# A stick-breaking attention layer on 8 cores: which engine multiplies beta by the scanned products

## The chip, the cores and the metric

The kernel runs on the 8 cores of one Trainium2 chip. Each core has a TensorE (matmuls, PE in the profile, with its weight loads as PEld), a VectorE (DVE), a ScalarE (ACT), a GpSimd (POOL) and a SyncE (SP) that issues its DMAs. The engines run their own instruction streams and meet at semaphores. Cores 0 to 3 are one die, 4 to 7 the other. The metric is the time on the device of the slowest core, in microseconds (us).

## The reference, cut to what matters

One decoder layer over 1024 tokens of width 1024: a mixer of two halves (a chunked spatial gate, and stick-breaking attention with 8 heads of 64), a cross-attention over 256 memory tokens, and a squared-ReLU MLP. The change touches the attention:

```
z        = q . k / sqrt(64)
A[t, s]  = sigmoid(z[t, s]) * prod over s < j < t of (1 - sigmoid(z[t, j]))     (0 where s >= t)
out[t]   = sum over s of A[t, s] * v[s]
```

The reference does the product in log space. The kernel does it directly: beta = sigmoid(z), m = sigmoid(-z), a running product of m from the right along s, and then beta times that product, moved by one place.

## The kernel before, in words

Every core takes 128 of the 1024 query tokens and computes the keys and values of all tokens that it needs by itself; nothing is exchanged between cores. All fp32 matmuls are done in three passes on a high and a low part: ScalarE rounds a tile to its high part (`split_hi`, L313 and L314), VectorE subtracts to get the low part (`split_lo`, L318 and L319, for weights `w_lo`, L349), and TensorE does hi.hi, hi.lo and lo.hi (L1125 to L1127). So each 1 MB unit of weights passes SP (load), ScalarE, VectorE and TensorE, and its place in memory is loaded again once TensorE has used it. L1131 is the line of all transposes, L1261 that of A times the values.

Every engine's stream is an order written out by hand. In the attention it runs over the heads h = 0 to 7:

- TensorE: transpose beta of head h (`turn_a(h)`, which waits for `weighed` of h and for the low part of the head before), `attend(h-1)`, the logits of head h+3, and a filler: the memory keys `mem_keys(f)` of the later cross-attention or the gate's `mix`. The fillers share PSUM bank 3: `mem_keys(f)` for f = 1 to 3 waits until VectorE has written the low part of `mem_keys(f-1)` (`mem_keys_lo`, in the profile mem_keys_T, L318). The load of weight unit 13 waits for `mem_keys(3)` to have used the first half of unit 10, which lies in the same place; `mem_keys(4)` needs unit 13.
- ScalarE: memory keys hi, A hi of head h (a_T, L313), then the two sigmoids of head h+2: one_minus_beta (L585) and beta (L591), then some weights.
- VectorE: memory keys lo, A lo of head h (a_T, L318), some weights' low parts, and the scan of head h+2 over one_minus_beta (L893). It runs in place, from the last column to the first.
- GpSimd: waits for the scan and for beta, multiplies beta by the scanned tile (L469, 128x1023 fp32, both inputs and the output in SBUF), and signals `weighed`. Between and behind these products it does the small rstd steps (L460, L461), whose results VectorE waits for.

`attend(7)` ends the stage: SP waits for it before it loads the weights of the output product's second half, into memory that the values had held. After that come the output product, the cross-attention and the MLP, all of the same making.

Of the kernel before, what the change touches and what calls it, by code (L numbers as in the profile page):

```python
# [22 lines left out]
P = 128  # L23
D = 1024
SEQ = 1024
# [6 lines left out]
HEADS = 8  # L32
HD = 64
N_MEM = 256
MB = N_MEM // P
# [89 lines left out]
def build(nc, first, x_later, x_rows, x_own, mem_t, mem_rows, weights, small, w_spatial, v_gain, final_gain, y):  # L125
# [3 lines left out]
    def at(name, shape, dtype, kb):  # L129
        return nc.alloc_sbuf_tensor_at(name, shape, dtype, offset=base + int(kb * KB))  # L130
# [32 lines left out]
    BETA = [at(f"beta{i}", [P, SEQ], F32, 64 + 4 * i) for i in range(3)]  # L163
    M = [at(f"one_minus_beta{i}", [P, SEQ], F32, 76 + 4 * i) for i in range(2)]
# [60 lines left out]
    def stat(n):  # L225
        st_at[0] += n
        return ST[:, st_at[0] - n:st_at[0]]

    SS, RS, NEGH = stat(TB), stat(TB), stat(TB)
    SSM, RSM = stat(MB), stat(MB)  # L230
    SGV, RGV, SA, RA = (stat(GROUPS) for _ in range(4))
# [12 lines left out]
    def sem(name):  # L244
        return nc.alloc_semaphore(name)
# [20 lines left out]
    u_gelu, gv_gelu, gv_sq, gv_summed, gv_gained, gv_scaled, vn_hi, vn_lo = (  # L266
        sem(n) for n in ("u_gelu", "gv_gelu", "gv_sq", "gv_summed", "gv_gained", "gv_scaled", "vn_hi", "vn_lo"))
    wsp_masked, wt_turned, wt_hi, wt_lo = (sem(n) for n in ("wsp_masked", "wt_turned", "wt_hi", "wt_lo"))
    mix_done, gated, a_sq, a_summed, a_scaled = (sem(n) for n in ("mix_done", "gated", "ga_sq", "ga_summed", "ga_scaled"))
    m_summed, m_hi, m_lo = (sem("mem_" + n) for n in ("summed", "hi", "lo"))  # L270

    kv2_done, kv2_hi, kv2_lo = (sem("kv2_" + n) for n in ("done", "hi", "lo"))
    z_done, sig, scanned, weighed, t_done, at_hi, at_lo, pv_done, o_done = (
        sem(n) for n in ("z_done", "sig", "scanned", "weighed", "t_done", "at_hi", "at_lo", "pv_done", "o_done"))
# [97 lines left out]
    with block:  # L372
# [63 lines left out]
        @block.gpsimd  # L436
        def _(pool):
            pool.memset(ident[:, :], 0.0).then_inc(made, 1)
            pool.memset(NEGH, -0.5).then_inc(made, 1)
            pool.memset(neg_raw[:, :], 0.0).then_inc(made, 1)  # L440
            pool.wait_ge(made, 3)
            pool.affine_select(out=ident[:, :], in_=ident[:, :], compare_op=ALU.not_equal, fill=1.0, base=0,
                               pattern=[[-1, P]], channel_multiplier=1).then_inc(made, 1)
            pool.affine_select(out=neg_raw[:, :], in_=neg_raw[:, :], compare_op=ALU.is_gt, fill=NEG, base=0,
                               pattern=[[-1, P]], channel_multiplier=1).then_inc(made, 1)

            means = [0]

            def step(instruction):

                instruction.then_inc(mean, 1)
                means[0] += 1
                pool.wait_ge(mean, means[0])

            def rstd(out, sums, width, before, count):

                pool.wait_ge(before, count)
                step(pool.tensor_scalar(out, sums, 1.0 / width, EPS, ALU.mult, ALU.add))  # L460
                pool.tensor_tensor(out, out, NEGH[:, 0:out.shape[1]], ALU.pow).then_inc(rstd_made, 1)  # L461

            rstd(RS, SS, D, x_summed, TB)

            def weigh(h):

                pool.wait_ge(scanned, h + 1)
                pool.wait_ge(sig, 2 * h + 2)
                pool.tensor_tensor(BETA[h % 3][:, 0:SEQ - 1], BETA[h % 3][:, 0:SEQ - 1], M[h % 2][:, 1:SEQ], ALU.mult).then_inc(weighed, 1)  # L469

            pool.wait_ge(wsp_in, 16)
            pool.affine_select(out=WSP[:, :, :], in_=WSP[:, :, :], compare_op=ALU.is_ge, fill=0.0, base=0,
                               pattern=[[0, GROUPS], [-1, P]], channel_multiplier=1).then_inc(wsp_masked, 1)
            for h in range(HEADS):
                weigh(h)
                if h == 0:
                    rstd(RSM, SSM, D, m_summed, MB)
                if h == 1:
                    rstd(RGV, SGV, P, gv_summed, 1)
            rstd(RO[:, 0:4], SO[:, 0:4], HD, o_summed, 1)  # L480
            rstd(RA, SA, P, a_summed, 1)
            rstd(RO[:, 4:8], SO[:, 4:8], HD, o_summed, 2)

            def row_rstd(r, n):

                pool.wait_ge(r.squared, 1)
                step(pool.tensor_scalar(HR[n], HSUM[n][:, 0:1], 1.0 / D, EPS, ALU.mult, ALU.add))
                pool.wait_ge(r.squared, 2)
                step(pool.tensor_scalar(HR[n], HSUM[n][:, 1:2], 1.0 / D, HR[n], ALU.mult, ALU.add))
                pool.tensor_tensor(HR[n], HR[n], NEGH[:, 0:1], ALU.pow).then_inc(rstd_made, 1)  # L490

            row_rstd(r1, 0)
            row_rstd(r2, 1)
            pool.wait_ge(rstd_made, RSTD_H2)
            pool.tensor_tensor(HR_SQ, HR[1], HR[1], ALU.mult).then_inc(hidden_scale, 1)
            row_rstd(r3, 2)
# [321 lines left out]
        def _(dve):  # L818
# [70 lines left out]
            def scan(h):  # L889

                dve.wait_ge(sig, 2 * h + 1)
                m = M[h % 2][:, ::-1]
                nc.vector.tensor_tensor_scan(m, m, m, 1.0, ALU.mult, ALU.bypass).then_inc(scanned, 1)  # L893

            def a_lo(h):
                for b in range(2):
                    dve.wait_ge(at_hi, 2 * h + b + 1)
                    split_lo(A_T[h % 2][:, 1, halves[b]], PS[:, b, :], A_T[h % 2][:, 0, halves[b]]).then_inc(at_lo, 1)
# [15 lines left out]
            def group_scale(tile, r, n, rstd, done):  # L914
                dve.wait_ge(rstd_made, rstd)
                v = tile.rearrange("p (g d) -> p g d", g=n)
                nc.vector.tensor_tensor(v, v, wide(r, tile.shape[1] // n), ALU.mult).then_inc(done, 1)

            scan(0)
            scan(1)  # L920
            values_lo(6)
            for k in range(KC):
# [27 lines left out]
            for h in range(HEADS):  # L950
# [16 lines left out]
                if h + 2 < HEADS:  # L967
                    scan(h + 2)
# [618 lines left out]
```

## Time and profile before

| | |
|---|---|
| median of 2 runs | 349.99 us (349.76 to 350.23) |
| profiled execution | 349.43 us, its span 347.0 us on the slowest core (core 5) |
| PE busy | 328.9 us, 95% of the span |
| DVE busy | 255.3 us, 74%, 289 instructions |
| ACT busy | 236.6 us, 68% |
| POOL busy | 33.4 us, 10%, 40 instructions |
| attention stage on core 5 | about 105 to 176 us of the span |

How to read it: times in the views are from the start of the span. The time on the device is 2.4 us more than the span. Busy shares are means over the whole span; in the attention VectorE has far more to do than its 74% tells, and a busy PE is not the same as a PE that nobody holds up. An instruction's duration and the distance to the next start are different things: on VectorE an instruction that waits for nothing starts some 0.08 us before the one ahead of it ends.

### The profile page before, as it was taken

How to read it: one execution, taken by the hardware profiler on the slowest of the kernel's cores; microseconds unless marked ns; L12 is line 12 of the kernel's file. 1: busy time of each engine (PE TensorE's matmuls, PEld its weight loads, DVE VectorE, ACT ScalarE, POOL GpSimd, SP SyncE). 2: the span in 40 equal slices, each digit the busy share in tenths (PEclk: the TensorE clock that was granted, in tenths of full speed). 3: DMA queues.
4: the chain of work that ended last, by engine and by line, in shares of the span. 5: the costliest groups of instructions: out<-in, count | busy, mean ns of one | idle time of the engine just before them, and what ended most of it. 6: DMA issues, size and time to landing. Idle time of an engine off the chain costs nothing.

```text
span 347.0 us, 4542 instructions; the slowest of 8 cores (340.8 to 347.0 us)
## 1 busy us (share of the span) xinstructions
PE 328.9 (95%) x1774; PEld 282.3 (81%) x1774; DVE 255.3 (74%) x289; ACT 236.6 (68%) x324; POOL 33.4 (10%) x40
## 2 busy tenths in 40 slices
PE   6999999998899999989998999999979999999992
PEld 5888888887688899979987888997758888888881
DVE  1765207996937888788947888869849977888763
ACT  4768635848746867495626598687879887777742
POOL 1000020000000652425010010000220000000001
PEclk9999999999999999998999999999998999999998
DMA  7999806308474130673069869859999999999901
GB/s 190 317 304 327 314 19 229 122 0 247 169 268 165 60 121 2 193 230 125 1 196 340 297 186 302 312 178 279 292 351 331 342 348 347 343 338 353 377 3 60
DMA packets 12404, 77.90 MB, mean 224 GB/s; under 512 B 1504, under 2 KB 1504, under 8 KB 3936
## 3 DMA queue, kind: packets, MB, share of 16 engines
q1 hardware_dynamic: 12240, 77.60, 67.1%
q8 instruction: 14, 0.23, 0.3%
q10 hardware_dynamic: 144, 0.02, 0.1%
q14 instruction: 6, 0.05, 0.1%
HBM read 77.09 MB, written 0.52 MB: 224 GB/s over the span
## 4 chain that ended last, share of the span: by engine, by line
PE 72%; DVE 14%; DMA 6%; ACT 5%; issue 2%; POOLq 0%; POOL 0%; DVEq 0%; ACTq 0%
PE ps L1125 21%; PE ps L1127 20%; PE ps L1126 20%; DVE w_lo L349 6%; DMA w_raw<-weights 5%; PE ps L1131 4%; DVE keys_T L318 3%; PE ps L1261 3%; DVE keys_scaled L847 1%; DMA gains_and_bias<-small 1%; ACT w_hi L313 1%; PE ps L1201 1%; PE ps L1202 1%; DVE q_T_lo L318 1%; DVE a_T L318 1%
## 5 line engine op out<-in xcount | busy, mean ns | idle before, releaser
L349 DVE TENSOR_TENSOR w_lo<-w_raw,w_hi 128x1024 fp32r<-128x1024 f32 (+1 forms) x88 | 135.5, 1575 | 28.9 <-ACT w_hi L313 28.8
L313 ACT ACTIVATE w_hi<-w_raw 128x1024 fp32r<-128x1024 f32 (+1 forms) x88 | 113.3, 1333 | 18.7 <-DMA w_raw<-weights 18.6
L1125 PE MATMUL ps<-w_hi,h_T 128*128 128x512 f32 x80 | 33.0, 412 | 2.7 <-DVE w_lo L349 2.2
L1125 PE MATMUL ps<-w_hi,xT_hi 128*128 128x512 f32 x80 | 31.6, 395 | 1.2 <-DVE w_lo L349 1.2
L1126 PE MATMUL ps<-w_lo,h_T 128*128 128x512 f32 x80 | 31.8, 398 | 0.0
L1127 PE MATMUL ps<-w_hi,h_T 128*128 128x512 f32 x80 | 31.8, 397 | 0.0
L1127 PE MATMUL ps<-w_hi,xT_lo 128*128 128x512 f32 x80 | 31.2, 390 | 0.0
L1126 PE MATMUL ps<-w_lo,xT_hi 128*128 128x512 f32 x80 | 31.2, 390 | 0.0
L1125 PE MATMUL ps<-w_hi,ff_hidden_T 128*128 128x512 f32 x64 | 25.0, 391 | 0.0
L1127 PE MATMUL ps<-w_hi,ff_hidden_T 128*128 128x512 f32 x64 | 24.9, 390 | 0.0
L1126 PE MATMUL ps<-w_lo,ff_hidden_T 128*128 128x512 f32 x64 | 24.9, 389 | 0.0
L1126 PE MATMUL ps<-xT_lo,w_hi 128*128 128x512 f32 x60 | 23.4, 389 | 0.0
L1125 PE MATMUL ps<-xT_hi,w_hi 128*128 128x512 f32 x60 | 23.4, 389 | 0.0
L1127 PE MATMUL ps<-xT_hi,w_lo 128*128 128x512 f32 x60 | 23.3, 389 | 0.0
L1125 PE MATMUL ps<-memT_hi,w_hi 128*128 128x256 f32 x64 | 19.0, 297 | 2.2 <-DVE w_lo L349 2.2
L1125 PEld LDWEIGHTS ps<-w_hi,h_T 128*128 128x128 f32 x80 | 15.4, 193 | 6.4 <-issue 2.6
L893 DVE TENSOR_TENSOR_SCAN one_minus_beta<-one_minus_beta 128x1024 f32<-128x1024 f32 x8 | 18.2, 2283 | 2.4 <-ACT one_minus_beta L585 2.2
L313 ACT ACTIVATE keys_T<-keys_scaled 64x512 fp32r<-64x512 f32 x16 | 10.1, 631 | 13.1 <-DVE keys_scaled L847 13.0
L469 POOL TENSOR_TENSOR beta<-beta,one_minus_beta 128x1023 f32<-128x1023 f32 x8 | 16.5, 2065 | 24.9 <-DVE one_minus_beta L893 24.9
L1125 PEld LDWEIGHTS ps<-w_hi,xT_hi 128*128 128x128 f32 x80 | 15.0, 188 | 4.6 <-issue 1.6
L1125 PE MATMUL ps<-w_hi,memT_hi 128*128 128x256 f32 x64 | 18.5, 289 | 0.0
L1127 PE MATMUL ps<-memT_hi,w_lo 128*128 128x256 f32 x64 | 18.4, 287 | 0.0
(212 smaller groups left out, 724.9 us busy)
## 6 DMA issues: line engine op xcount, KB each, us to landing
w_raw<-weights SPq DMA_DIRECT2D x58, 1024.0 KB, 11.0
x_rows<-x_rows SPq DMA_DIRECT2D x4, 1024.0 KB, 20.4
x_and_key_weights<-first SPq DMA_DIRECT2D x7, 512.0 KB, 9.8
x_later<-x_later SPq DMA_DIRECT2D x4, 512.0 KB, 16.7
w_raw_A<-weights SPq DMA_DIRECT2D x1, 1024.0 KB, 5.9
w_raw_B<-weights SPq DMA_DIRECT2D x1, 1024.0 KB, 10.3
memT<-mem_t SPq DMA_DIRECT2D x1, 1024.0 KB, 6.0
mem_rows<-mem_rows SPq DMA_DIRECT2D x1, 1024.0 KB, 7.0
```

The lines of the kernel that those rows point to most:

```text
L313: return nc.scalar.activation(out, src, ACT.Copy)
L318: return nc.vector.tensor_tensor(out, src, f32(hi), ALU.subtract)
L349: dve.tensor_tensor(piece(W_LO, u, j), raw_piece(u, j), f32(piece(W_HI, u, j)), ALU.subtract).then_inc(w_lo, 1)
L469: pool.tensor_tensor(BETA[h % 3][:, 0:SEQ - 1], BETA[h % 3][:, 0:SEQ - 1], M[h % 2][:, 1:SEQ], ALU.mult).then_inc(weighed, 1)
L847: nc.vector.tensor_tensor(KS[:, i % 2, :], PS[:, i, :] if half else K_RAW[:, i, :], R[:, halves[half]], ALU.mult).then_inc(k_scaled, 1)
L893: nc.vector.tensor_tensor_scan(m, m, m, 1.0, ALU.mult, ALU.bypass).then_inc(scanned, 1)
L1125: mm(out, s_hi, m_hi, start=first, stop=False)
L1126: mm(out, s_hi, m_lo, start=False, stop=False)
L1127: return mm(out, s_lo, m_hi, start=False, stop=last)
L1131: last = nc.tensor.transpose(PS[:, bank, tok(q)], chunk(k), ident[:, :])
L1201: mm(out, Q_HI[:, odd, f, :], KT[:, f, odd, halves[half]], start=True, stop=False)
L1261: last = mm(PS[:, 2, tok(h % 4)], A_T[h % 2][:, part, tok(tb)], V[:, tb, h, :], start=tb == 0 and part == 0, stop=tb == TB - 1 and part == 1)
```

## The change

The eight products go from GpSimd to VectorE, each right behind its scan. VectorE then waits for beta (`sig`, 2h+2) and for its own scan (`scanned`, h+1), and signals `weighed` itself. GpSimd keeps the mask of the spatial weights and the rstd steps, in the same order among themselves.

```diff
@@ gpsimd @@
-            def weigh(h):
-
-                pool.wait_ge(scanned, h + 1)
-                pool.wait_ge(sig, 2 * h + 2)
-                pool.tensor_tensor(BETA[h % 3][:, 0:SEQ - 1], BETA[h % 3][:, 0:SEQ - 1], M[h % 2][:, 1:SEQ], ALU.mult).then_inc(weighed, 1)
-
             pool.wait_ge(wsp_in, 16)
             pool.affine_select(out=WSP[:, :, :], ...).then_inc(wsp_masked, 1)
-            for h in range(HEADS):
-                weigh(h)
-                if h == 0:
-                    rstd(RSM, SSM, D, m_summed, MB)
-                if h == 1:
-                    rstd(RGV, SGV, P, gv_summed, 1)
+            rstd(RSM, SSM, D, m_summed, MB)
+            rstd(RGV, SGV, P, gv_summed, 1)
             rstd(RO[:, 0:4], SO[:, 0:4], HD, o_summed, 1)
@@ vector, scan(h) @@
                 nc.vector.tensor_tensor_scan(m, m, m, 1.0, ALU.mult, ALU.bypass).then_inc(scanned, 1)
+                dve.wait_ge(sig, 2 * h + 2)
+                dve.wait_ge(scanned, h + 1)
+                nc.vector.tensor_tensor(BETA[h % 3][:, 0:SEQ - 1], BETA[h % 3][:, 0:SEQ - 1], M[h % 2][:, 1:SEQ], ALU.mult).then_inc(weighed, 1)
```

VectorE from the weight piece ahead of the scan of head 3 to the scan of head 4, before. The rows named one_minus_beta are the scans, mem_keys_T is `mem_keys_lo`, a_T is A's low part:

```order
L349 TENSOR_TENSOR w_lo_62<-w_raw_72,w_hi_52 128x1024
L893 SCALAR_TENSOR_TENSOR one_minus_beta_94<-one_minus_beta_94 128x1024
L318 TENSOR_TENSOR mem_keys_T<-ps,mem_keys_T 128x256
L318 TENSOR_TENSOR a_T_95<-ps,a_T_95 128x512 x2
L349 TENSOR_TENSOR w_lo_62<-w_raw_72,w_hi_52 128x1024
L893 SCALAR_TENSOR_TENSOR one_minus_beta_93<-one_minus_beta_93 128x1024
```

The same stretch with the change:

```order
L349 TENSOR_TENSOR w_lo_62<-w_raw_72,w_hi_52 128x1024
L883 SCALAR_TENSOR_TENSOR one_minus_beta_94<-one_minus_beta_94 128x1024
L886 TENSOR_TENSOR beta_90<-beta_90,one_minus_beta_94 128x1023
L318 TENSOR_TENSOR mem_keys_T<-ps,mem_keys_T 128x256
L318 TENSOR_TENSOR a_T_95<-ps,a_T_95 128x512 x2
L349 TENSOR_TENSOR w_lo_62<-w_raw_72,w_hi_52 128x1024
L883 SCALAR_TENSOR_TENSOR one_minus_beta_93<-one_minus_beta_93 128x1024
L886 TENSOR_TENSOR beta_91<-beta_91,one_minus_beta_93 128x1023
```

Each scan is followed by a product of 1023 columns, and what stood behind the scan, here the memory keys' low part, now stands behind the product too.

GpSimd around its first products; - is before, + with the change:

```order
 L461 TENSOR_TENSOR row_stats<-row_stats 128x8
-L472 AFFINE_SELECT w_spatial_masked<-w_spatial_masked 128x512
-L469 TENSOR_TENSOR beta_90<-beta_90,one_minus_beta_93 128x1023
+L466 AFFINE_SELECT w_spatial_masked<-w_spatial_masked 128x512
 L460 TENSOR_SCALAR row_stats<-row_stats 128x2
 L461 TENSOR_TENSOR row_stats<-row_stats 128x2
-L469 TENSOR_TENSOR beta_91<-beta_91,one_minus_beta_94 128x1023
-L460 TENSOR_SCALAR row_stats<-row_stats 128x4
-L461 TENSOR_TENSOR row_stats<-row_stats 128x4
-L469 TENSOR_TENSOR beta_92<-beta_92,one_minus_beta_93 128x1023
```

The rstd steps that stood behind a product on GpSimd now wait only for their sums.

## Rows read from the trace of the kernel before

**Rows 1.** Spans of cores: from the first to the last instruction, granted clock.
```profile
core 0: 346.0 us, clock 0.993
core 4: 340.8 us, clock 0.998
core 5: 347.0 us, clock 0.987
```

**Rows 2.** Chain of waits, core 5: start us, length us, what.
```profile
139.49 7.31 DMA w_raw<-weights
...
154.80 1.99 DVE w_lo L349
...
156.83 0.55 PE ps L1125
```

**Rows 3.** Chain of waits, core 5, from the stage's end.
```profile
175.75 9.91 DMA w_raw<-weights
```

**Rows 4.** Timeline, VectorE, core 5: start, length, instruction, idle before.
```profile
133.77 2.28 DVE L893 TENSOR_TENSOR_SCAN one_minus_beta<-one_minus_beta 128x1024 f32<-128x1024 f32 x1
135.97 0.40 DVE L318 TENSOR_TENSOR mem_keys_T<-ps,mem_keys_T 128x256 fp32r<-128x256 f32 x1
...
137.48 1.73 DVE L349 TENSOR_TENSOR w_lo<-w_raw,w_hi 128x1024 fp32r<-128x1024 f32 x1
...
142.06 1.29 DVE L318 TENSOR_TENSOR a_T<-ps,a_T 128x512 fp32r<-128x512 f32 x2 [0.29 <-ACT a_T L313]
143.47 2.29 DVE L893 TENSOR_TENSOR_SCAN one_minus_beta<-one_minus_beta 128x1024 f32<-128x1024 f32 x1
148.40 1.29 DVE L318 TENSOR_TENSOR a_T<-ps,a_T 128x512 fp32r<-128x512 f32 x2 [2.63 <-ACT a_T L313]
...
150.20 1.22 DVE L349 TENSOR_TENSOR w_lo<-w_raw,w_hi 128x1024 fp32r<-128x1024 f32 x1
151.33 2.29 DVE L893 TENSOR_TENSOR_SCAN one_minus_beta<-one_minus_beta 128x1024 f32<-128x1024 f32 x1
...
154.71 2.07 DVE L349 TENSOR_TENSOR w_lo<-w_raw,w_hi 128x1024 fp32r<-128x1024 f32 x1
```

**Rows 5.** The page's costliest groups: count, busy us, mean ns, idle before.
```profile
L469 POOL TENSOR_TENSOR beta<-beta,one_minus_beta 128x1023 f32<-128x1023 f32 x8 | 16.5, 2065 | 24.9 <-DVE one_minus_beta L893 24.9
```

**Rows 6.** Timeline, VectorE, core 5: a product and a step that waits for it.
```profile
214.32 0.42 DVE L1036 TENSOR_TENSOR scores_scaled<-ps,mem_rstd_rows 128x256 f32<-128x256 f32 x1
214.77 0.42 DVE L1038 TENSOR_REDUCE row_stats<-scores_scaled 128x1 f32<-128x256 f32 x1
```

**Rows 7.** Timeline, GpSimd, core 5.
```profile
153.70 2.00 POOL L469 TENSOR_TENSOR beta<-beta,one_minus_beta 128x1023 f32<-128x1023 f32 x1 [5.86 <-DVE one_minus_beta L893]
```

**Rows 8.** Timeline, ScalarE, core 5, after head 2's scan.
```profile
127.94 0.63 ACT L313 ACTIVATE gate_v_norm<-gate_v 128x512 fp32r<-128x512 f32 x1 [2.02 <-DVE gate_v L917]
```

**Rows 9.** Timeline, TensorE, core 5, the start of mem_keys(3).
```profile
137.81 0.33 PE L1125 MATMUL ps<-memT_hi,w_hi 128*128 128x256 f32 x1
```

**Rows 10.** Chain of waits, core 0, behind head 7's scan.
```profile
159.25 2.00 POOL beta L469
161.61 1.01 POOL row_stats L461
...
164.25 0.69 DVE u_gated L917
...
169.93 0.41 PE ps L1131 x2
```

**Rows 11.** Timeline, VectorE, core 0: the gate's sum of squares.
```profile
161.63 0.67 DVE L912 TENSOR_REDUCE row_stats<-gate_squares 128x4 f32<-128x512 f32 x1
```

**Rows 12.** Timeline, VectorE, core 4: A's low part of head 4.
```profile
146.00 1.29 DVE L318 TENSOR_TENSOR a_T<-ps,a_T 128x512 fp32r<-128x512 f32 x2 [0.64 <-ACT a_T L313]
```

**Rows 13.** Core 5: window, us, busy (count) of PE, PEld, DVE, ACT, POOL, clock, DMA, GB/s.
```profile
153.00:160.00 7.00, 4.78 (x29) 4.57 (x28) 7.00 (x10) 3.27 (x5) 2.94 (x2) 0.78 0.89 280
```

**Rows 14.** The same window of core 0.
```profile
153.00:160.00 7.00, 4.78 (x43) 4.57 (x41) 7.00 (x9) 3.95 (x6) 2.75 (x2) 1.00 0.92 305
```

## The prediction

> **What bounds the kernel now.** I read the cores first: core 5 ends last at 347.0 us, core 0 at 346.0, while core 4, the neighbour of core 5 in numbering, is done at 340.8 [rows 1]. The profiled execution took 349.43 us on the device, 2.4 over core 5's span; the median of the runs shown is 349.99, 0.56 more. The sum is made against 347.0 and carried to the median at the end.
>
> Then the chain of waits of core 5 in the attention. Before 139.5 it is TensorE alone. At 139.49 it turns to the load of a weight unit (number 13), which begins as soon as `mem_keys(3)` has used the first half of unit 10 and lands 7.31 us later. From there it runs through ScalarE to VectorE, and ends with a `w_lo` from 154.80 to 156.79; TensorE, which had nothing to do in between, goes on at 156.83 [rows 2]. So in this stretch **the end is set by VectorE's order and by one load**, not by TensorE. The chain's next turn away from TensorE is at 175.75: the load that waits for `attend(7)`, 9.91 us long [rows 3]. Whatever moves `attend(7)` moves that load, the second half of the output product and all that is behind it; nothing in the later stages waits for a clock of its own, so a delay at 175.75 goes through to the end.
>
> Third, the timeline of VectorE from 133.77 (scan of head 3) to 156.78 (end of that `w_lo`), to see how much room it has: a pause of 0.29 ahead of 142.06 and one of 2.63 ahead of 148.40, both waiting for ScalarE, and 0.12 between the end of a_T at 143.35 and the scan at 143.47 [rows 4]. An instruction behind a pause also loses the 0.08 or so by which neighbours overlap, so the room is 0.29 + 2.63 + 0.12 + 3 x 0.08 = 3.3 us.
>
> GpSimd's products: eight of 2.07 us, and it had waited 24.9 us for the scans ahead of them [rows 5]. They are behind nobody; the question is who waits for them.
>
> **What is removed.** TensorE needs a product at the transposes of its head. In core 5's stage TensorE has no pause other than the one that ends at 156.83, so seven or eight products end before they are wanted and their removal gives nothing there. Two other things go. (1) While GpSimd multiplies, a VectorE instruction with both inputs in SBUF does not run: the `w_lo` at 154.71 took 2.07 and ended 1.08 after the product of 153.70 to 155.70, and the one at 137.48, which a product meets in the same way, took 1.73 [rows 4, 7]. Undisturbed, the same instruction takes 1.22, at 150.20 [rows 4]. That gives back 0.51 + 0.85 = 1.36 us of VectorE's time between 133.77 and 156.78. (2) On core 0 the chain goes behind head 7's scan through the product (159.25 to 161.25) and two rstds, 1.37 for the first (to 162.62), to `u_gated` at 164.25 and from there to a transpose at 169.93 [rows 10]. I come back to this.
>
> **What is added.** Eight products on VectorE. No row shows one. The nearest is `w_lo` at 150.20: two fp32 inputs and an output in SBUF, 1024 columns, 1.22 us, with 1.13 to the next start [rows 4]. The product also waits for its own scan; a step that waits for the one ahead started 214.77 - 214.32 - 0.42 = 0.03 after its end [rows 6], where an unbound one starts 0.09 before (150.20 + 1.22 - 151.33). So a product moves what is behind it by 0.12 + 1.13 = **1.25 us**; the bounds are half of it (0.6, as if two columns went per step, for which no row of this form speaks) and GpSimd's own 2.07. I take 1.25. The wait for beta costs nothing: ScalarE makes beta in the 1.05 us behind one_minus_beta, the scan lasts 2.28.
>
> The Trainium skill, page "VectorE: DVE Perf Modes", section "The DRAIN you can't avoid", has a rule on that wait: by its measurement a semaphore between VectorE instructions costs nothing extra. The row says 0.12 each. By the page the five products counted below would come to 0.6 us less.
>
> **Who pays, in order of time.** Heads 0 and 1: their products fall ahead of 119.98, where VectorE had been waiting for ScalarE and, at the memory's low parts, for GpSimd; nothing moves. Head 2: VectorE's gate scaling stands right behind its scan and ScalarE waits for it (2.02 us ahead of 127.94) [rows 8]. ScalarE's sigmoids of head 3 are behind that, so they and the scan of head 3 start 1.24 later, at 135.01.
>
> Head 3: product behind the scan, so `mem_keys_lo(2)`, which ended at 135.97 + 0.40 = 136.37, ends at 136.37 + 1.24 + 1.25 = 138.86. TensorE wants it at 137.81 [rows 9]. This is the **new wait**: about 1.0 us. Queued behind it on TensorE are `mem_keys(3)`, the next transposes and, through its use of unit 10, the load of unit 13, which now starts near 140.5 and lands near 147.8.
>
> Heads 3 to 6 on VectorE: from the scan of head 3 to the `w_lo` that TensorE waits for there are four products. The balance: +1.24 (late start) + 4 x 1.25 - 1.36 (no longer held by GpSimd) - 3.3 (the room, all used up) = **+1.6 us**. The load alone would ask for +1.0, plus the product of head 6 (1.25) less 0.85: +1.4. Both agree closely and the later one counts: TensorE goes on at 158.4 instead of 156.83.
>
> Head 7 and the rest, core 5: its TensorE was slow for a while behind the pause that ends at 156.83, granted clock 0.78 over 153 to 160, which is the level of 1.2 GHz for a part of it [rows 13]. So the eighth product falls beside TensorE's own work, and `attend(7)` moves by the same 1.6. On core 0, whose TensorE kept its clock (1.00) [rows 14], the chain is the one of [rows 10]: the scan of head 7 is 1.6 late, a product of 1.25 comes ahead of the gate's sum, and that sum (it ended at 162.30 [rows 11]) no longer queues behind a product and another rstd: 164.25 - 162.30 = 1.95 becomes 1.4. That is 1.6 + 1.25 - 0.55 = **2.3 us**, and since TensorE waited at 169.93 it goes through. Core 0 ends at 346.0 + 2.3 = 348.3, core 5 at 347.0 + 1.6 = 348.6.
>
> Cores like core 4 pay more: its unit 13 had come early, its pause ahead of a_T was 0.64 instead of 2.63 [rows 12], so 2.0 less room: +3.6 us there, and as on core 0 up to 0.7 more. It ends near 345 and still is not last.
>
> Sum: 348.6 + 2.4 = 351.0 against the profiled 349.43; against the median, 349.99 + 1.6 = **351.6 us**.
>
> **Rivals.**
> A, not slower: the products fit into VectorE's room. It turns on one place: `mem_keys_lo(2)` had 137.81 - 136.37 = 1.44 us to spare and two products come ahead of it, so at 0.72 us or less each TensorE does not wait there. At 0.6 each the later balance is 5 x 0.6 - 1.36 - 3.3, under zero, and the load decides: 0.6 - 0.85, about -0.3; 349.7 to 350.0. For it: VectorE's room and what GpSimd held up. Against: the 1.22 of `w_lo` for the same amount of data. The Trainium skill, page "GPSIMD Engine Reference", section "Engine selection", would have such a product on VectorE and calls GpSimd about twice as slow with two inputs; the trace has 2.07 against 1.22, but the rule prices the product and not what is queued behind it. If the product's latency alone counted, only the one at 159.25 on core 0 would give something, 0.8 us: 349.2.
>
> B, the clock too: the two pauses of TensorE (1.0 at 137.8, 2.5 instead of 2.2 at 156) bring the slow level where it kept the high one. Price: core 5 restarted 156.83 and core 0 at 157.02, yet core 5's `attend(7)` ended at 175.72 and core 0's at 174.95; so a slow spell costs about 1 us. For each new one 1 us: 352.6 to 353.5. For it: core 5 showed it. Against: core 0 had as long a pause in the same place (busy 4.78 of 7 us, as core 5) and stayed at 1.00 [rows 13, 14].
>
> C, the loads collide: core 4 reached its output weights 3.0 us before core 5; with the change both of a pair are held by VectorE, and the lead shrinks to about 1 us. If they share the way to memory, core 5's 9.91 us load grows, by at most what separated the best and the worst (7.31 for one unit alone against 9.91): 2.6, up to 354.2. It could also shorten it by 1, since the early core no longer gets ahead with the next units.
>
> D, the change does nothing measurable in any part: the order of instructions shows eight products on VectorE, so only by A.
>
> **How the numbers follow.** Forecast 0.60 with its own range 350.9 to 352.4 (the product 1.13 to 1.3, runs scattered by 0.25), A 0.13 at 349.2 to 350.0, B 0.13, C 0.14. A range from 350.0 to 353.5 holds the forecast, most of B, half of C and the edge of A, about 0.8. A measurement here can tell 2%, 7 us, from no change. None of the cases reaches that: within 2% 0.96, slower by more 0.03 (B and C together with a third wait), faster by more 0.01.
>
> **What would show it.** Right: in the attention eight products of about 1.22 us, each 0.03 behind its scan; a pause of TensorE of about 1 us at the start of `mem_keys(3)`, with VectorE's memory keys named; VectorE without a pause over 0.2 us from 135 to 158; all instructions of `w_lo` at 1.22; the pause at `mem_keys(4)` ending near 158.4; `attend(7)` near 177.3 on core 5 and core 0; cores 1, 3, 4 and 7 later by 3 us or more, so closer to the others. Wrong: a product far from 1.22; no pause at `mem_keys(3)`; a later stage in which the delay shrinks or grows by over half a us; or a core of the early group that ends last.

## The result and the profile after

The changed kernel is slower by a little: 352.81 us median of all 11 runs (351.3 and up) against 350.2 of 10 of the kernel before. Both kernels have runs in which a die is disturbed and 12 to 25 us are lost, and the ratio, here and below, leaves them out. It is **1.0061, 95% interval 1.0043 to 1.0079**, about 2.1 us. By the 2% that count as a difference it is "same". The forecast was 351.6, +1.6.

The profiled execution took 352.94 us. Its cores end at 346.9, 349.1, 346.1, **351.2**, 345.2, 347.7, 346.0 and 349.4: the last is now core 3, which had ended early in the execution before (341.7). Which cores are early differs from one execution of the kernel before to the next (core 0 ended between 339.9 and 348.2), so it is the spread that can be compared: 340.8 to 347.0 before, 345.2 to 351.2 with the change.

VectorE on core 3 with the change, from its timeline (start, length, instruction):

```profile
108.82 2.29 DVE L883 TENSOR_TENSOR_SCAN one_minus_beta<-one_minus_beta 128x1024 f32<-128x1024 f32 x1 [2.21 <-ACT one_minus_beta L575]
111.22 1.23 DVE L886 TENSOR_TENSOR beta<-beta,one_minus_beta 128x1023 f32<-128x1023 f32 x1
112.36 2.28 DVE L883 TENSOR_TENSOR_SCAN one_minus_beta<-one_minus_beta 128x1024 f32<-128x1024 f32 x1
...
135.63 2.28 DVE L883 TENSOR_TENSOR_SCAN one_minus_beta<-one_minus_beta 128x1024 f32<-128x1024 f32 x1
138.02 1.23 DVE L886 TENSOR_TENSOR beta<-beta,one_minus_beta 128x1023 f32<-128x1023 f32 x1
139.16 0.42 DVE L318 TENSOR_TENSOR mem_keys_T<-ps,mem_keys_T 128x256 fp32r<-128x256 f32 x1
...
158.07 1.22 DVE L349 TENSOR_TENSOR w_lo<-w_raw,w_hi 128x1024 fp32r<-128x1024 f32 x1
```

The product lasts 1.23 us, as its nearest row did [rows 4]. But it starts 0.11 behind the end of its scan (111.22 - 108.82 - 2.29), so what follows is moved by (112.36 - 108.82) - 2.20 = 1.34 us, not 1.25; 2.20 is the distance that a scan alone had (135.97 - 133.77 in [rows 4]). The last line is the low part that `mem_keys(4)` waits for. It takes 1.22 instead of 2.07 [rows 4] and ends at 159.29.

To compare cores and kernels I count from the start of each core's first scan, up to which nothing is changed. The **low part's end** comes on core 3 at 159.29 - 108.82 = 50.47. In the kernel before it came between 46.76 (cores 1, 3, 4 and 7) and 48.47 (core 5), as the load of unit 13 was early or late. With the change all eight cores have 50.45 to 50.47: neither the load nor the clock has a say here any more. From 134.49 on VectorE works without a pause, in its own order; ahead of that it still waits for ScalarE (1.38 us for w_hi), whose work hangs in turn on VectorE's scaled gate.

Who waits on core 3 with the change, from 120 to 180 us (engine, line waited for: total, times, longest):

```profile
PE ps L1118 <- DVE w_lo L349: 2.7, 1, 2.7
PE ps L1254 <- DVE mem_rstd_rows L965: 1.4, 1, 1.4
```

The first is the known pause in `mem_keys(4)`, 2.74 instead of 2.2. The second is new, and it is not the one that was forecast. TensorE's timeline of core 3:

```profile
127.83 1.03 PE L1124 MATMUL ps<-identity,beta 128*128 128x128 f32 x8
130.25 1.42 PE L1254 MATMUL ps<-values,a_T 128*128 128x128 f32 x11 [1.39 <-DVE mem_rstd_rows L965]
```

`attend(0)` writes PSUM bank 2 and waits until VectorE has copied the memory rstds out of it; that copy stands three places behind the scan of head 2. At `mem_keys(3)`, where the pause was forecast, TensorE is by now so late that it finds the low part ready.

Behind the low part the cores part again. Cores 5 and 3 with the change, busy time by window (columns as in rows 13):

```profile
162.00:180.00 18.00, 16.60 (x135) 16.04 (x135) 16.49 (x31) 9.86 (x19) 2.56 (x4) 1.00 0.14 46
```

```profile
162.00:180.00 18.00, 18.00 (x131) 18.00 (x129) 14.65 (x28) 10.56 (x20) 2.56 (x4) 0.81 0.01 2
```

On core 5 (first) TensorE runs at 1.00 and waits 1.4 us for VectorE; on core 3 it has a granted clock of 0.81, so for over a third of this window the level of 1.2 GHz, and is busy throughout. VectorE's reduction behind `attend(7)` starts 69.4 us behind the first scan on the four cores at or near full clock (0, 4, 5, 6), 71.0 on cores 1, 2 and 7, and 72.2 on core 3. In the kernel before it was 64.8 to 67.4. Where the clock stayed full, the distance from the low part's end to this point was 18.0 us before (66.38 - 48.38 on core 0) and is 18.97 with the change (69.42 - 50.45), so product 7 adds 1.0 there.

The chain of waits of core 5 and of core 3 behind that (start, length, what), core 5 first:

```profile
161.38 1.22 DVE beta L886
...
166.12 1.17 POOL row_stats L461
167.31 0.69 DVE u_gated L910
...
178.40 11.39 DMA w_raw<-weights
```

```profile
181.41 12.87 DMA w_raw<-weights
```

The gate's sum now needs one rstd of GpSimd and no product: the chain of [rows 10] has lost its 2.00 us on GpSimd, and has 1.34 on VectorE in its place. The load behind `attend(7)` is longer than before, 11.4 and 12.9 against 9.9 [rows 3].

### The profile page after: what moved, and what is told of

It is laid out like the page before. It is cut to its first block, busy times and chain, and to the rows that moved or that the text cites. A ratio compares the mean times of both kernels' runs of the same rounds, so it can differ in the third digit from the quotient of the medians.

```text
span 351.2 us, 4542 instructions; the slowest of 8 cores (345.2 to 351.2 us)
## 1 busy us (share of the span) xinstructions
PE 330.7 (94%) x1774; PEld 283.7 (81%) x1774; DVE 261.6 (74%) x297; ACT 237.0 (67%) x324; POOL 16.8 (5%) x32
## 4 chain that ended last, share of the span: by engine, by line
PE 67%; DVE 19%; ACT 6%; DMA 5%; issue 2%; POOLq 0%; SPq 0%; POOL 0%; DVEq 0%; ACTq 0%
PE ps L1118 20%; PE ps L1120 19%; PE ps L1119 19%; DVE w_lo L349 6%; DMA w_raw<-weights 4%; PE ps L1124 3%; DVE one_minus_beta L883 3%; DVE keys_T L318 3%; PE ps L1254 2%; DVE beta L886 2%; ACT w_hi L313 2%; DMA gains_and_bias<-small 1%; DVE a_T L318 1%; DVE keys_scaled L837 1%; DVE q_T_lo L318 1%
## 5 line engine op out<-in xcount | busy, mean ns | idle before, releaser
L1118 PE MATMUL ps<-w_hi,h_T 128*128 128x512 f32 x80 | 32.2, 403 | 2.7 <-DVE w_lo L349 2.2
L1120 PE MATMUL ps<-w_hi,h_T 128*128 128x512 f32 x80 | 31.3, 391 | 0.0
L1118 PE MATMUL ps<-memT_hi,w_hi 128*128 128x256 f32 x64 | 19.8, 309 | 2.7 <-DVE w_lo L349 2.7
L1119 PE MATMUL ps<-memT_lo,w_hi 128*128 128x256 f32 x64 | 18.9, 296 | 0.0
L1254 PE MATMUL ps<-values,a_T 128*128 128x128 f32 x128 | 17.4, 294 | 1.4 <-DVE mem_rstd_rows L965 1.4
```

The source lines that it names most:

```text
L1118: mm(out, s_hi, m_hi, start=first, stop=False)
L1119: mm(out, s_hi, m_lo, start=False, stop=False)
L1120: return mm(out, s_lo, m_hi, start=False, stop=last)
L1254: last = mm(PS[:, 2, tok(h % 4)], A_T[h % 2][:, part, tok(tb)], V[:, tb, h, :], start=tb == 0 and part == 0, stop=tb == TB - 1 and part == 1)
```

## The experiments

Theory V: VectorE's order sets the stage, and a product costs 1.34 us where VectorE has no room and nothing where it has. Its rivals are named in the expectations; rival C there is the clock, which the prediction calls B. Line numbers differ a little between the kernels; operations are known by their tiles. All instants in the table are from the start of the first scan, in the profiled execution, over the eight cores.

| kernel | low part's end | gate's last scaling starts | reduction behind attend(7) | ratio to before (95%) |
|---|---|---|---|---|
| before | 46.76 to 48.47 | 54.0 to 55.8 | 64.8 to 67.4 | 1 |
| changed | 50.45 to 50.47 | 58.7 | 69.4 to 72.2 | 1.0061 (1.0043 to 1.0079) |
| e1 copy first | 50.55 to 50.76 | 58.8 to 59.0 | 69.5 to 71.1 | 1.0116 (1.0057 to 1.0176) |
| e2 copy and scaling first | 48.38 to 48.40 | 56.6 | 67.4 to 69.0 | 0.9999 (0.9947 to 1.0051) |
| e3 changed, busy pause | 50.44 to 51.12 | 58.7 to 59.4 | 69.4 to 70.1 | 1.0044 (1.0013 to 1.0075) |
| e4 first two only | 46.77 to 48.00 | 54.1 to 55.3 | 64.8 to 67.0 | 1.0007 (0.9979 to 1.0036) |
| e5 deferred | 47.33 to 47.43 | 56.5 | 67.2 to 67.3 | 1.0011 (0.9966 to 1.0056) |
| e6 deferred, busy pause | 47.33 | 56.5 | 67.2 | too few runs |
| e7 before, busy pause | 46.76 to 48.40 | 54.0 to 55.7 | 65.3 to 66.4 | 0.9992 (0.9952 to 1.0033) |
| e8 changed again | 50.45 to 51.92 | 58.7 to 60.2 | 69.4 to 71.0 | 1.0126 (1.0049 to 1.0204) |
| e9 six at its scan | 47.23 to 48.41 | 54.5 to 55.7 | 65.3 to 68.8 | one run |
| e10 six later | 45.91 to 47.47 | 54.3 to 55.9 | 65.1 to 66.6 | 0.9972 (0.9935 to 1.0009) |
| e11 first and deferred | 46.86 to 47.48 | 56.0 to 56.6 | 66.7 to 67.4 | 0.9980 (0.9955 to 1.0005) |
| e12 six later again | 45.91 to 47.63 | 54.3 to 56.1 | 65.1 to 66.8 | 1.0006 (0.9970 to 1.0041) |

**e1, is the new pause the cost?**

```diff
+                if h == 0:
+                    dve.wait_ge(wide_turned, 3)
+                    nc.vector.tensor_copy(RM[:, :], PS[:, 2, quarts[0]]).then_inc(rows_copied, 1)
                 if h + 2 < HEADS:
                     scan(h + 2)
                 if h == 0:
                     group_scale(GV[:, :], RGV, GROUPS, RSTD_GV, gv_scaled)
-                    dve.wait_ge(wide_turned, 3)
-                    nc.vector.tensor_copy(RM[:, :], PS[:, 2, quarts[0]]).then_inc(rows_copied, 1)
```

> The changed kernel, with VectorE's copy of the memory rstds out of PSUM bank 2 moved ahead of the scan and product of head 2; attend(0) waits for that copy. Instants are counted from the start of the first scan. Theory V (VectorE's own order sets the stage): the 1.39 us pause of TensorE at attend(0) goes, one of 1.1 to 1.3 us comes at mem_keys(3), where VectorE's low part is still late; the weights' low part that mem_keys(4) waits for ends at 50.4 as in the changed kernel; the time stays at 1.005 to 1.008 of the kernel before. Rival P (the pause at attend(0) is what the change costs): no pause takes its place, that end comes at about 49.1, the time falls by 1.4 us to about 1.002.

The pause at `attend(0)` is gone, and on TensorE's timeline of core 4 the one of the forecast stands in its place:

```profile
137.03 0.22 PE L1198 MATMUL ps<-causal_neg,identity_r 128*128 128x128 f32 x1
138.81 0.39 PE L1119 MATMUL ps<-memT_hi,w_hi 128*128 128x256 f32 x1 [1.55 <-DVE mem_keys_T L318]
```

It is 1.55, larger than the 1.1 to 1.3 expected. The low part ends at 50.6, no earlier than with the change, and the time did not fall: 1.0116 from four runs, above the 1.005 to 1.008 expected, with an interval that holds it. Rival P is out: moving TensorE's first pause elsewhere gains nothing, since TensorE waits for VectorE later anyway. The forecast's place for the pause was right but for the copy that it had missed.

**e2, one product off VectorE's path.** As e1, with the line `group_scale(GV...)` ahead of the scan too.

> The changed kernel, with that copy and the gate's scaling both ahead of the scan and product of head 2, so that ScalarE gets the scaled gate early and head 3's scan starts as in the kernel before. Theory V: one product (1.34 us) leaves VectorE's chain, the low part that mem_keys(4) waits for ends at 49.1 instead of 50.46 on every core, no pause at attend(0), at most 0.3 us at mem_keys(3); time about 1.3 us below the changed kernel, 1.001 to 1.004 of before. Rival P: as e1, since both take the same pause away. Rival C (the clock's slow spells set the slowest core): the time stays within 0.5 us of the changed kernel's.

No pause but the one in `mem_keys(4)` and, on two cores, one of 1.4 us at the transpose behind the gate; the low part ends at 48.39, 2.07 earlier than with the change where 1.3 was expected. Core 3's VectorE shows why (start, length, instruction, idle before):

```profile
124.13 0.68 DVE L910 TENSOR_TENSOR gate_v<-gate_v,row_stats 128x512 f32<-128x512 f32 x1
124.73 0.42 DVE L963 COPY mem_rstd_rows<-ps 128x256 f32<-128x256 f32 x1
...
131.19 1.23 DVE L349 TENSOR_TENSOR w_lo<-w_raw,w_hi 128x1024 fp32r<-128x1024 f32 x1 [0.40 <-ACT w_hi L313]
132.34 2.28 DVE L883 TENSOR_TENSOR_SCAN one_minus_beta<-one_minus_beta 128x1024 f32<-128x1024 f32 x1
```

The two now run at once behind a_T, and ahead of the `w_lo` VectorE is idle for 0.40 where it was 1.38 with the change. The product (1.34) left the path, and 0.7 us of waiting with it. The time is that of before, with all eight products on VectorE, and all three of its runs (349.4 to 349.7) lie below all four of e1 (352.3 to 356.2) on the same chip. Part of this is a better order and not the product's place: in the kernel before the scaling stood behind the scan too, and that kernel with the scaling ahead was not run. e5 leaves the scaling where it was and asks only for the place.

**e3, the slow level of TensorE.**

```diff
                 for k in range(KC):
                     u = U_K2 + 2 * (f // 4) + k // 4
+                    if f == 4 and k == 6:
+                        for _ in range(24):
+                            nc.tensor.transpose(PS[:, 5, tok(0)], ident[:, :], ident[:, :])
                     wait_unit(u, k % 4)
```

> The changed kernel, with 24 transposes of the identity into an unused PSUM bank in TensorE's 2.7 us pause in mem_keys(4), ahead of the wait for the weights' low part; 24 x 0.109 = 2.6 us, so they end before the pause would. Rival C (part of the loss is TensorE's slow level behind the longer pause): the granted clock is 1.00 on all cores between 153 and 180, attend(7)'s reduction starts at 69.4 on every core instead of 69.4 to 72.2, and the time falls by 1 to 1.5 us against the changed kernel, to 1.001 to 1.004 of before. Theory V alone (VectorE's order sets all): the low part still ends at 50.46, and the time does not move by more than 0.4 us.

Core 1, by window, with TensorE kept busy in the pause:

```profile
153.00:162.00 9.00, 8.90 (x79) 8.67 (x78) 8.79 (x7) 5.14 (x8) 0.00 (x0) 1.00 0.90 280
162.00:180.00 18.00, 16.61 (x133) 15.99 (x133) 16.39 (x31) 9.84 (x19) 2.57 (x5) 1.00 0.11 35
```

All eight cores have a granted clock of 1.00 in both windows, against 0.81 to 0.97 on five of them with the change. Seven cores reach the reduction at 69.4; core 4, whose low part came 0.66 late, at 70.1. So the slow spell followed the pause. At that point it is worth 1.6 us (71.0) to 2.8 us (72.2) on cores 1, 2, 7 and 3; core 0, the fifth (0.88 and 0.97 in the two windows), lost only 0.05. In the whole time the gain is not separated: 1.0044, whose interval overlaps that of the changed kernel; it was expected to be 1 to 1.5 us.

**e4, two products where there is room.** In the kernel before, `scan(h)` also multiplies for h < 2, and GpSimd begins at head 2.

> The kernel before, with only the products of heads 0 and 1 on VectorE, right behind their scans; heads 2 to 7 stay on GpSimd. Theory V: these two fall into time in which VectorE waited for ScalarE and GpSimd, the eight low parts of the memory take 3.5 us instead of 5.4, nothing behind 120 us moves, and the time is that of before within 0.3 us (0.999 to 1.001). Rival L (each product costs its length wherever it stands): 2 x 1.34 = 2.7 us slower, 1.008.

```profile
111.18 1.23 DVE L895 TENSOR_TENSOR beta<-beta,one_minus_beta 128x1023 f32<-128x1023 f32 x1
...
116.51 3.67 DVE L319 SCALAR_TENSOR_TENSOR memT_lo<-memT,gains_and_bias,memT_hi 128x256 fp32r<-128x256 f32 x8
120.45 0.75 DVE L319 SCALAR_TENSOR_TENSOR values<-ps,row_stats,values 128x512 fp32r<-128x512 f32 x1 [0.27 <-ACT values L314]
```

On core 1 VectorE still waits 0.27 for ScalarE behind them, the low part comes no later than before, and the ratio is 1.0007: the two products cost nothing that can be seen. Rival L is out.

**e5, all products on VectorE, but later.** `product(h)` becomes a function of its own; heads 0, 1 and 5 call it right behind the scan, the others here:

```diff
                 a_lo(h)
+                if h in (2, 3):
+                    product(h + 1)
...
                 if h == 1:
                     split_lo(VN[:, 1, :], GV[:, :], VN[:, 0, :]).then_inc(vn_lo, 1)
+                    product(2)
...
                 if h in (4, 5):
                     weight_lo(dve, U_K2 + 3, h - 4)
+                if h == 5:
+                    product(6)
```

and `product(7)` behind `mem_keys_lo(4)`.

> All eight products on VectorE as in the changed kernel, but those of heads 2, 3, 4, 6 and 7 stand a few instructions behind their scans, where VectorE waited for ScalarE or where TensorE does not yet want them; heads 0, 1 and 5 stay right behind. Theory V: a product that is not tied to the instruction ahead costs 1.14 us instead of 1.34; no pause at attend(0); the weights' low part for mem_keys(4) ends at 47.6 after the first scan's start on cores whose load comes late (48.4 before, 50.46 in the changed kernel) and near 47 on the others; the gate's last scaling starts at 55.7 to 56.0 and attend(7)'s reduction at 66.5 on cores at full clock. So the time is that of the kernel before within 0.7 us (0.998 to 1.002), although VectorE does all the added work. Rival L (VectorE's added 9 us is what costs, wherever it stands): as slow as the changed kernel, 1.006.

VectorE, core 3:

```profile
138.92 1.21 DVE L891 TENSOR_TENSOR beta<-beta,one_minus_beta 128x1023 f32<-128x1023 f32 x1
140.06 1.22 DVE L349 TENSOR_TENSOR w_lo<-w_raw,w_hi 128x1024 fp32r<-128x1024 f32 x1
...
155.87 1.22 DVE L349 TENSOR_TENSOR w_lo<-w_raw,w_hi 128x1024 fp32r<-128x1024 f32 x1
157.00 1.22 DVE L891 TENSOR_TENSOR beta<-beta,one_minus_beta 128x1023 f32<-128x1023 f32 x1
```

An untied product moves the next instruction by 1.14. The low part ends at 47.34, 3.1 us ahead of the changed kernel, with the same work on the same engine. Behind it the expected numbers were too good by 0.5 to 0.8: the gate's scaling starts at 56.5, and TensorE has a pause of 1.04 for product 7, which I had put too late. The time is that of the kernel before. This is the direct test of the place: five runs of e5, 348.1 to 350.7, all lie below three of the changed kernel beside it on the same chip (e8), 351.8 to 353.6. **e6**, the same with 12 transposes in the pause, had too few runs for a ratio, and in the trace the stage's instants are the same to 0.1 us, so it tells nothing on the clock: e5 has no slow spell there to remove.

> As e5, with 12 transposes of the identity (1.3 us) in TensorE's pause in mem_keys(4). Theory V plus C: granted clock 1.00 on all cores behind 153 us, attend(7)'s reduction at 66.5 on every core, and a time 0.3 to 1.2 us under e5, 0.995 to 0.999 of the kernel before. Without an effect of the clock: the same as e5.

**e7, the kernel before with a busy pause** (20 transposes).

> The kernel before with 20 transposes (2.2 us) in the same pause. Rival C as a part of the cause: the late cores' clock stays at 1.00 and attend(7)'s reduction starts at 66.4 instead of up to 67.4 on them; 0.3 to 1 us faster than before (0.997 to 0.999). The early cores, whose pause was 0.74 us, lose up to 1.5 us and still do not end last. Without an effect of the clock: 1.000 or slower.

The late cores reach the reduction at 66.4, as expected, the early ones lose 0.6; 0.9992 does not tell 0.3 us from none. **e8**, the changed kernel beside e5 to e7, is slower again, by more than expected: 1.0126 for 1.005 to 1.008, from three runs, with an interval that begins at 1.0049 and reaches over 2%. So the sign is confirmed, and the 2.1 us only within wide bounds. On one core a late load, for which ScalarE waited 2.55 us, took the low part to 51.92, so a load can still hold it up.

> The changed kernel once more, beside the three others on one chip. All theories: 1.005 to 1.008 of the kernel before; the low part for mem_keys(4) ends at 50.46 on every core, and TensorE pauses 1.39 us at attend(0) and 2.74 us in mem_keys(4).

**e9 and e10, what GpSimd held up.** The kernel before, with product 6 alone on VectorE: right behind its scan (e9), or behind the low part (e10).

```diff
+                if h == 4:          # e9, behind scan(6)
+                    product(6)
+                if h == 5:          # e10, behind weight_lo(U_K2 + 3, 1)
+                    product(6)
```

> The kernel before, with only the product of head 6 on VectorE, right behind its scan. In the kernel before GpSimd's product of that head held up the weights' low part for mem_keys(4) by 0.85 us. Theory V: the instruction takes 1.22 instead of 2.07 and stands 1.34 later, so it ends 0.5 later than in the kernel before: near 47.3 on early cores (46.77 before), near 48.9 on late ones (48.4). Rival S (the held-up port is worth more than the product costs): it ends earlier than 46.77.

> The kernel before, with only the product of head 6 on VectorE, behind that low part instead of ahead of it. Theory V: the low part ends 0.85 earlier than in the kernel before (45.9 on early cores, 47.5 on late ones), the product then costs 1.14, so the gate's last scaling starts 0.3 later than before (54.3 early, 56.0 late). The time is that of before within 0.5 us.

Core 1 of e9, then core 1 of e10:

```profile
151.00 1.23 DVE L901 TENSOR_TENSOR beta<-beta,one_minus_beta 128x1023 f32<-128x1023 f32 x1
152.15 1.28 DVE L318 TENSOR_TENSOR a_T<-ps,a_T 128x512 fp32r<-128x512 f32 x2
153.35 1.22 DVE L349 TENSOR_TENSOR w_lo<-w_raw,w_hi 128x1024 fp32r<-128x1024 f32 x1
```

```profile
152.81 1.22 DVE L349 TENSOR_TENSOR w_lo<-w_raw,w_hi 128x1024 fp32r<-128x1024 f32 x1
153.94 1.22 DVE L901 TENSOR_TENSOR beta<-beta,one_minus_beta 128x1023 f32<-128x1023 f32 x1
```

The `w_lo` takes 1.22 in both, 2.07 in the kernel before [rows 4]. On early cores e9 ends it at 47.23, 0.47 later than before (1.34 - 0.85 = 0.49), and e10 at 45.91, 0.85 earlier. Both are as forecast to 0.1 us, and rival S is out. On the latest core e9 ended at 48.4, not 48.9. The product stands behind the wait for ScalarE and cannot have filled it; that wait was 1.89 us on this core, where the latest core of the kernel before had 2.63 [rows 4], so it was less late from the start. e10's 0.9972 looked like a gain; **e12**, the same kernel with more runs on another chip, has 1.0006.

> The kernel of e10 once more, with more rounds, for whether it is faster than the kernel before. Theory V: only what GpSimd held up (0.85 us) is won on cores whose TensorE pause comes from VectorE and load, so 0.995 to 0.999. If e10's 0.9972 was chance: an interval around 1.000.

**e11, e2's and e5's orders together.**

> All products on VectorE, placed as in e5, and the copy and the gate's scaling ahead of head 2's scan as in e2. Theory V: VectorE gains a further 0.7 us ahead of head 3's scan, so the low part for mem_keys(4) ends at 46.6 to 47.4 (late loads may hold it), the last scaling of the gate at 55.8 to 56.5, attend(7)'s reduction at 66.5 to 67.2; time 0.996 to 1.001 of the kernel before.

The low part comes at 46.87, the reduction at 66.8, and 0.9980 has 1 within its interval. That interval, 0.9955 to 1.0005, lies wholly below the changed kernel's 1.0043 to 1.0079, which those of e2 and e5 do not. No version here is clearly faster than the kernel before.

**What the average core pays.** The metric sees only the slowest core. The mean span of all eight cores, over the runs that enter the ratios, is 348.0 us for the changed kernel (e8) and 345.6 for e5, against 343.1 for the kernel before beside them; for e11 it is 345.0 against 343.4. So the change costs an average core 4.9 us, and the deferred products still cost it 2.5 and 1.5. On the slowest core they show nothing: all of e5's cores reach the reduction at 67.2 to 67.3, where the latest one had 67.4 before.

## Why the prediction was right, and where not

The sign came out, the size nearly (+2.1 for +1.6), and so did the core of the mechanism: VectorE's order, filled by the products, decides when `mem_keys(4)` goes on. But the way from there to the time was not as forecast, and the closeness of the size is in part luck. Three of the prediction's own four signs of being wrong were met: no pause at `mem_keys(3)`, a later stage in which the delay shrinks by over half a us, and a core of the early group that ends last. Only the fourth, a product far from 1.22, was not. Its steps, one by one:

- **The product's length** was right (1.23 for 1.22), **its cost** too small: the tie to its own scan adds 0.20 (starts 0.11 behind instead of 0.09 ahead), not 0.12. I had the dependent start of 0.03 from a short product ahead [rows 6]; behind a scan it is 0.11. Over five products that is the 0.45 us between a balance of 1.6 and the measured 2.0 to 2.1 (50.45 - 48.47 on core 5, 50.45 - 48.38 on core 0). The Trainium skill, page "VectorE: DVE Perf Modes", section "The DRAIN you can't avoid", has the semaphore between VectorE instructions at no extra cost in its measurement. Here untied products cost 1.14 (e5) and tied ones 1.34, so 0.20 each for the tie, and the measurement decides.
- **The new wait at mem_keys(3)** is the step that failed. The list of what stands behind head 2's scan had the gate's scaling and left out the copy for which `attend(0)` waits. Before, that copy ended 0.14 us ahead of `attend(0)` (core 5, VectorE and TensorE), so TensorE's row showed no pause, and nothing pointed to it but the code:

```profile
127.83 0.42 DVE L972 COPY mem_rstd_rows<-ps 128x256 f32<-128x256 f32 x1
128.39 1.98 PE L1261 MATMUL ps<-values,a_T 128*128 128x128 f32 x16
```

  e1 brings the forecast pause back with the low part at 50.6 instead of 50.5, so which of the two places has the pause made no difference.
- **The room of 3.3 us** and **the 1.36 us no longer held up** were right: VectorE has no pause left from 134 to 161, and e9 and e10 measure the second half of the 1.36 as 0.85. The Trainium skill, page "SBUF — State Buffer", section "SBUF: two separate sides", states the reason: VectorE and GpSimd share a port pair, which works as a lock between a VectorE operation with two SBUF inputs and a GpSimd operation that reads SBUF; whichever starts first keeps it for its whole instruction. The 2.07 that falls to 1.22 when GpSimd does not multiply agrees with it.
- **Core 0's chain**: forecast +2.3 at the gate's scaling, measured 58.69 - 55.66 = +3.0. It has the 2.1 of the low part, a product of 1.34 and 0.4 saved on GpSimd instead of 0.55.
- **The early cores**: forecast +3.6 and "still not last". +3.7 was measured (50.46 - 46.76). But core 3, one of them in the execution before, did end last, and this was named as a sign of being wrong.
- **From the stage's end to the end** the delay was to go through in full. It did not: core 5 reached the reduction 2.0 later behind its first scan (69.42 for 67.44) and ended 0.7 later (347.7 for 347.0, forecast 348.6); core 0 was 3.1 later there (69.47 for 66.38) and ended 0.9 later (346.9 for 346.0, forecast 348.3). The two cores on which the sum was made lost less than it said, and another core, with a slow spell, made up the time.
- **Rival B, the clock**, had 0.13 and came true as well. It was priced at 1 us; on the traces it is 1.6 to 2.8 at the stage's end, on four of eight cores. It gave core 3 the 2.8 us by which it stands out; but as all cores are now equally late, any could end last, and without the spell, by subtraction, core 3's 348.4 would still have been above core 5's 347.7. e3 shows that the spell follows the pause.
- **Rival C, the loads**: they did get longer (9.9 to 11.4 and 12.9), but from the reduction to the end core 3 took 170.2 us, where core 5 had taken 171.2 before. So the longer load added nothing that can be seen. In both traces the rest goes by pairs of cores (0 and 1, 2 and 3, and so on): the one that reaches the reduction later takes longer from there, 170.8 to 171.2 before and 169.7 to 171.0 with the change, against 168.2 to 169.2 and 167.6 to 168.9 for its partner. Over all fourteen traces it is so in 47 of 56 pairs. That fits the rival's thought that a pair shares something and that the later one lost less when the earlier one was no longer far ahead. No run tests it, so why the rest is shorter stays open.

For the profiled executions the account is: first scan 0.5 later (108.82 against 108.31, nothing of the change), reduction 4.8 later behind it (72.22 against 67.44: 2.0 the low part, 1.0 product 7, and 1.8 the clock, 2.8 on core 3 less the 1.0 that core 5 had lost before), rest 1.1 shorter, in all the 4.2 us between the spans 347.0 and 351.2. Against the 2.1 of the ratio this is one pair of executions: the profiled one before was 0.8 under its median of 350.2.

## What to carry to other kernels

Before moving work onto an engine, list everything that its stream has behind the place and who waits for each, the small copies too: a wait that is met by a hair shows no pause in the profile. Then put the moved instruction where the engine already waits, and not directly behind the one whose result it needs: here the same eight products cost the slowest core 2 us behind their scans and nothing that could be measured a few places later. Look at the mean of the cores as well as at the slowest: it moved by 4.9 us where the metric moved by 2.1 (by 4.4 in the same runs as the mean). If all cores reach a point at the same instant to 0.02 us where they had differed by 1.7, one engine's order, and not loads or clocks, is what sets it.

## What the runs showed of the hardware

- A VectorE instruction that waits for a scan just ahead starts 0.11 us behind its end; behind a short product 0.03 [rows 6]; one that waits for nothing starts 0.08 ahead of it.
- The same product, fp32 with two inputs in SBUF, takes 1.23 us on VectorE and 2.00 [rows 7], in the mean 2.07 [rows 5], on GpSimd.
- TensorE at the same pause of 2.7 us kept 1.00 on three cores and went to the lower level on five. Core 3 was lowest, 0.81 over the 27 us from 153 to 180, so by that mean some 10 us at 1.2 GHz. With 24 transposes that nobody reads in the pause it kept 1.00 on all eight.
